# Reordering VectorE's work in the token tiles of a chunked state-space scan: score matrix ahead of the state's input, gate of a finished tile after the read of the inter-tile product

## The edit

In each token tile VectorE makes the state's input `xdte` after the score matrix of the tile's first group instead of ahead of it. The gate of a finished tile, which stood at that tile's end, now stands in the next tile, behind the read of the first group's inter-tile product into `off`; for the last tile it stays at the end. Both become small functions; no instruction is added or removed, and each keeps its shapes and its semaphores.

```diff
--- before.py
+++ after.py
@@ -2726,16 +2726,23 @@
         dve.wait_ge(S("cum_read"), 1)
         dve.wait_ge(S("scan_exps"), 1)
         dve.wait_ge(S("zs_silu"), TT)
+        def scan_gated(t):
+
+            dve.wait_ge(S("scan_y"), 2 * t + 2)
+            v.tensor_tensor(yt[:, t, :], yt[:, t, :], zs[:, t, :], ALU.mult).then_inc(S("y_gated"), 1)
+
+        def to_state(t):
+
+            if t:
+                dve.wait_ge(S("scan_st"), 2 * t)
+            v.tensor_tensor(heads(xdte[:, :]), heads(xdt[:, :]), per_head(3, t, 0, H1), ALU.mult)\
+                .then_inc(S("xdte_made"), 1)
+
         for t in range(TT):
             if t:
                 dve.wait_ge(S("scan_diag"), 2 * t)
                 dve.wait_ge(S("xdte_made"), t)
                 weighted_x(t)
-            if t < TT - 1:
-                if t:
-                    dve.wait_ge(S("scan_st"), 2 * t)
-                v.tensor_tensor(heads(xdte[:, :]), heads(xdt[:, :]), per_head(3, t, 0, H1), ALU.mult)\
-                    .then_inc(S("xdte_made"), 1)
             for g in range(GROUPS):
                 n = 2 * t + g
                 cols = slice(g * 512, g * 512 + 512)
@@ -2743,10 +2750,14 @@
                 v.tensor_tensor(dec[g][:, :, :], dec[g][:, :, :],
                                 cbm[:, 4 * g + t, :].unsqueeze(1).to_broadcast([P, HG, P]), ALU.mult)\
                     .then_inc(S("scan_m"), 1)
+                if g == 0 and t < TT - 1:
+                    to_state(t)
                 if t:
                     dve.wait_ge(S("scan_off"), n - 1)
                     v.tensor_tensor(heads(off[:, :]), heads(PM[:, 3, :]), per_head(2, t, g), ALU.mult)\
                         .then_inc(S("off_read"), 1)
+                if g == 0 and t:
+                    scan_gated(t - 1)
                 if g and t < TT - 1:
                     log_decays(t + 1)
                 if n == 1:
@@ -2769,8 +2780,7 @@
                         v.tensor_tensor(hst[:, cols], hst[:, cols], PM[:, 3, :], ALU.add).then_inc(S("hst_made"), 1)
                     else:
                         v.tensor_copy(hst[:, cols], PM[:, 3, :]).then_inc(S("hst_made"), 1)
-            dve.wait_ge(S("scan_y"), 2 * t + 2)
-            v.tensor_tensor(yt[:, t, :], yt[:, t, :], zs[:, t, :], ALU.mult).then_inc(S("y_gated"), 1)
+        scan_gated(TT - 1)
         split_tiles("y_ssm", 8, lambda k: col_a[:, C_SSG + k:C_SSG + k + 1], 0)
 
         first, second = slice(0, 512), slice(512, DM)
```

## The program it belongs to

```python
def ssd_scan(xs, dt, a, b_in, c_in, d_skip):
    xdt = xf * dt
    a_cum = cumsum(dt * a)                       # within a chunk, per head
    decay = exp(where(causal, a_cum_l - a_cum_s, -inf))
    cb = einsum("bclgn,bcsgn->bcgls", cc, bc)
    y_diag = einsum("bcgrls,bcsgrp->bclgrp", cb * decay, xdt)
    chunk_states = einsum("bclgn,bcgrl,bclgrp->bcgrpn", bc, exp(a_cum_end - a_cum), xdt)
    h = h * exp(a_cum_end) + chunk_states        # over the chunks, prev is h before the chunk
    y_off = einsum("bclgn,bcgrpn,bcgrl->bclgrp", cc, prev, exp(a_cum))
    return y_diag + y_off + xf * d_skip

y_ssm = rms_norm(y * silu(z_ssm), ssm_norm_gain)
mixed = concatenate([y_attn, y_ssm], -1) @ w_out
```

## The kernel as it stood

| | |
|---|---|
| time, median of 3 runs | 1746.16 us (1744.46 to 1749.25) |
| profiled execution: its own time, its span | 1744.47 us, 1742.8 us |
| busy: TensorE (PE) | 1710.4 us, 98% |
| busy: VectorE (DVE) | 1041.2 us, 60% |
| busy: ScalarE (ACT) | 885.9 us, 51% |
| busy: GpSimd (POOL) | 417.3 us, 24% |
| chain that ended last | PE 90%, DVE 5%, issue 2%, ACT 2%, POOL 1% |
| granted TensorE clock, mean | 0.997 |

### Its profile

How to read it: one execution, slowest core, us unless ns; L and a number is a source line. 1 busy time by engine, 2 the same in 40 slices (tenths; PEclk the granted TensorE clock), 3 DMA queues, 4 the chain that set the end, 5 groups by cost and what they waited for, 6 DMA issues and landing times.

```text
span 1742.8 us, 21223 instructions
## 1 busy us (share of the span) xinstructions
PE 1710.4 (98%) x8271; PEld 1367.7 (78%) x8271; DVE 1041.2 (60%) x1410; ACT 885.9 (51%) x1428; POOL 417.3 (24%) x235
## 2 busy tenths in 40 slices
PE   7999999999999999999999999998999999999997
PEld 5888777778787867876888888888866798888886
DVE  6611576685977357954455565596457245565488
ACT  4324665557545253255564545456676356363553
POOL 0443322123245233433400000104410340010100
PEclk9999999999999999999999999999999999999999
DMA  8524322221232321311277775782220247776695
GB/s 315 208 94 121 97 61 61 74 65 58 73 118 64 129 72 55 110 67 37 76 214 185 178 186 153 155 213 82 91 72 1 97 141 168 196 153 188 145 216 134
DMA packets 108223, 214.48 MB, mean 123 GB/s; under 512 B 6777, under 2 KB 8958, under 8 KB 108126
## 3 DMA queue, kind: packets, MB, share of 16 engines
q1 hardware_dynamic: 88062, 173.32, 30.1%
q0 software_dynamic: 20064, 39.85, 13.5%
HBM read 205.88 MB, written 2.10 MB: 119 GB/s over the span
## 4 chain that ended last, share of the span: by engine, by line
PE 90%; DVE 5%; issue 2%; ACT 2%; POOL 1%; DMA 0%; SPq 0%; DVEq 0%; ACTq 0%; POOLq 0%
PE PDT L825 10%; PE PDT L827 10%; PE PDT L826 10%; PE PDT L814 7%; PE PDT L816 7%; PE PDT L815 7%; PE PM L1022 5%; PE PM L1017 5%; PE PM L1015 5%; PE PM L1197 2%; PE PM L1471 2%; PE PDT L1432 2%; PE PM L1432 2%; PE PM L1164 1%; PE PM L1224 1%
## 5 line engine op out<-in xcount | busy, mean ns | idle before, releaser
L2259 POOL TENSOR_TENSOR wlo<-wraw,whi 128x512 fp32r<-128x512 f32 (+5 forms) x112 | 325.2, 2920 | 633.7 <-ACT whi L1633 458.4
L825 PE MATMUL PDT<-hhi,whi 128*128 128x512 f32 x796 | 312.3, 392 | 0.6 <-POOL wlo L2259 0.6
L827 PE MATMUL PDT<-hhi,wlo 128*128 128x512 f32 x796 | 310.2, 390 | 0.0
L826 PE MATMUL PDT<-hlo,whi 128*128 128x512 f32 x796 | 310.1, 390 | 0.0
L2956 DVE TENSOR_TENSOR wlo<-wraw,whi 128x2048 fp32r<-128x2048 f32 x82 | 187.9, 2291 | 197.1 <-ACT whi L1751 197.0
L1751 ACT ACTIVATE whi<-wraw 128x2048 fp32r<-128x2048 f32 x82 | 157.1, 1916 | 260.8 <-PE PM L1022 122.5
L814 PE MATMUL PDT<-whi,hhi 128*128 128x512 f32 (+1 forms) x592 | 233.3, 394 | 1.1 <-DVE hlo L2691 0.6
L816 PE MATMUL PDT<-whi,hlo 128*128 128x512 f32 (+1 forms) x592 | 227.9, 385 | 0.0
L815 PE MATMUL PDT<-wlo,hhi 128*128 128x512 f32 (+1 forms) x592 | 227.8, 385 | 0.0
L1633 ACT ACTIVATE whi<-wraw 128x2048 fp32r<-128x2048 f32 (+3 forms) x71 | 129.2, 1820 | 175.3 <-PE PDT L816 75.5
L2386 POOL DMA_DIRECT2D wraw<-in_mlp_w x38 | 49.4, 1301 | 542.2 <-DMA wraw<-in_mlp_w 476.4
(11 more groups left out here) (424 smaller groups left out, 2861.0 us busy)
## 6 DMA issues: line engine op xcount, KB each, us to landing
wraw<-in_mlp_w SPq DMA_DIRECT2D x72, 1024.0 KB, 5.2
wraw<-in_mlp_w POOLq DMA_DIRECT2D x38, 1024.0 KB, 8.8
wraw<-in_w_in SPq DMA_DIRECT2D x26, 1024.0 KB, 5.0
wraw<-in_even_w_in SPq DMA_DIRECT2D x16, 1024.0 KB, 5.1
w_ada<-in_w_ada SPq DMA_DIRECT2D x11, 1024.0 KB, 13.2
wraw<-in_w_out SPq DMA_DIRECT2D x8, 1024.0 KB, 4.9
swapped<-qk_sb SPq DMA_DIRECT2D x16, 256.0 KB, 7.1
wraw<-in_even_w_out SPq DMA_DIRECT2D x4, 1024.0 KB, 5.0
```

The lines of the kernel that those rows point to most:

```text
L825: mm(bank, sth, hi[:, k0 + k, :], start=start and k == 0, stop=False)
L826: mm(bank, sth, lo[:, k0 + k, :], start=False, stop=False)
L827: last = mm(bank, stl, hi[:, k0 + k, :], start=False, stop=stop and k == 3)
L2259: part = g.tensor_tensor(wlo[base % 2][:, cols], wraw[base % 2][:, cols], fl(whi[base % 2][:, cols]), ALU.subtract)
```

## Expected

The prediction took TensorE to set the time inside the scan, with VectorE nearly as full. Its terms, -1.3 + 0.6 + about 0.7 us, made a change of nearly nothing: 1746 us, range 1743 to 1749.5.

## Measured

About level: a run takes 0.27% more time than it did.

The changed kernel took 1750.83 us (median of 11 runs, 1749.31 to 1752.54), the kernel before 1744.52 us beside it (11 runs). The ratio is 1.0027 with a 95% interval of 1.0018 to 1.0036: slower, by about 4.7 us (the two medians lie 6.3 us apart; single runs of each kernel scatter over 3 to 5 us). The profiled execution took 1749.48 us, with a span of 1747.6 us, 4.8 us longer than before, and all of it lies in the scan: the eviction at 494.65 us, the first after the eight steps, now comes at 499.48, and the steps begin at the same time (first diagonal product at 429.54 instead of 429.49).

A forecast was written before the change was run, and what follows sets the result against it.

The forecast's parts named there:

- TensorE sets the time inside the scan: In the two middle token tiles TensorE is busy 17.63 and 17.68 of 18.50 us, so reordering can give back 1.7 us.
- the earlier score matrix gives back 1.3 us of TensorE's waits: In the scan's middle tiles, TensorE's two waits for the score matrix, 1.3 us together, should go.
- of which 0.6 come back: In the first middle tile, about half of the 1.3 us returns as waits behind an unchanged sum of VectorE work.
- the gate would be late by about 4.1 us: The gate on VectorE ends at 466.3 instead of 462.2 us, with ScalarE's sum of squares, rounding and next exponential behind it.
- ScalarE's second-tile exponential by 1.5 us: After 2.65 us of ScalarE idle time, the exponential of the tile's second group comes about 1.5 us later.
- "about 0.7" us: Term added for the late second-group exponential, delaying a score matrix and log decays that TensorE needs at once.
- strongest way to the other side: ScalarE's delay repeats in both middle tiles and shifts GpSimd's split onto busiest VectorE work: 3 us each, 1752 us.
- "slower": Forecast outcome for the whole kernel, beside faster (0.05) and within 0.3% (0.89); its chance was 0.06.

## Looking back

### Why the prediction was wrong

The forecast was 1746 us (1743 to 1749.5), a change of nearly nothing; the kernel took 1750.83 us, a ratio of 1.0027, still within 0.3% but outside the range. The main cause: putting the gate behind the read of the inter-tile product makes a finished tile's gate end about 5 us later (448.7 instead of 443.7 us in the first middle tile), and ScalarE, whose order is fixed, holds its sum of squares, weight rounding, eviction and next exponential behind it. The exponentials of the second groups then start 1.75 and 2.1 us after their sums are ready, and VectorE, which was busy for 18.24 of the first middle tile's 18.50 us before, stands idle for 1.70 and 2.27 us until it can make the score matrices from them. TensorE in turn waits 1.42 and 1.79 us for these score matrices, and its clock falls after each wait. The two middle tiles grow from 18.50 us each to 20.21 and 20.78 us. With the gate moved alone the kernel took 1749.82 us (ratio 1.0024); with the score matrix ahead of the state's input alone, 1746.24 us (1.0008, interval 0.9999 to 1.0017).

Point by point:

- That TensorE sets the time inside the scan: not so in the first middle tile. There the chain that ended last, followed back from the last instruction to what released each step, ran on VectorE before the change, and on VectorE and ScalarE after it.
- That the earlier score matrix gives back 1.3 us of TensorE's waits, of which 0.6 come back: the waits for the first groups' score matrices did go, but with that move alone all of it came back as waits for log decays and states. The scan was 0.6 us longer in the trace, not 0.7 shorter; the whole time cannot be told from that of the kernel before.
- That the gate would be late by about 4.1 us and ScalarE's second-tile exponential by 1.5 us: the right mechanism, 2.1 us measured. The step that failed is its price, "about 0.7" us in a sum of "-1.3 + 0.6 + about 0.7". In the trace the gate's move cost about 4 us, the 4.8 us of the whole change less 0.6 to 0.8 for the other move. The price had three faults.
- First, it counted one tile. In the first middle tile ScalarE had 3.34 us idle between the gate and the exponential, the gate came 4.95 us later, and so the exponential came late there as well: by about 1.6 us by this subtraction, 1.5 us measured (452.69 instead of 451.18 us). And VectorE had only 0.26 us idle in that tile to take the delay up. The forecast had this repetition only in its strongest way to the other side, together with GpSimd's shifted split, at 3 us a tile and 1752 us, and gave "slower" a chance of 0.06. That way is the one that came about, with 4.8 us in the trace instead of 6.
- Second, it had no clock in it. TensorE's four sums of log decays behind each wait took 2.04 and 2.05 us instead of 1.04 us, at a granted clock of 0.66 and 0.65 on average: a single product of 0.63 us beside 0.39 us. In the first middle tile this cost the kernel nothing that the trace shows, since the chain lay on VectorE and ScalarE until the next late score matrix, and TensorE would only have waited longer for that. In the second it lengthened the scan by 1.0 us, because TensorE waited for nothing from there to the scan's end.
- Third, GpSimd was left out of the sum. Its split follows ScalarE's rounding, so it too came 5 us later and stretched the first middle tile's second score matrix to 2.15 us (1.60 before) and its log decays to 2.75 us (2.28 before). With the splits held until the log decays were made, TensorE's wait for the first middle tile's score matrix fell from 1.42 to 0.50 us, while the second tile's, 1.79 us in the changed kernel, grew to 2.29 us, on ScalarE's account; the kernel still took 1749.82 us.

Along the chain the 4.8 us of the trace add up as follows. VectorE enters the first middle tile 0.8 us later (443.33 instead of 442.51 us), because the state's input, made later, pushes its skip term and log decays beside GpSimd's first split; with the score matrix ahead of the state's input alone it was the same 0.8 us. From there to the second tile's log decays it is idle for 1.70 + 2.27 = 3.97 us instead of 1.33, which is 2.6 us more. The slower sums in the second tile are 1.0 us. What is left, about 0.4 us, is by difference what the splits stretch VectorE's work more than they did before.

That the gate's lateness acts through ScalarE's order and through the place of GpSimd's split is shown by taking both away: with the gate where the change put it, the sum of squares behind the next exponential and the splits held, the kernel took 1745.85 us (ratio 1.0005, interval 0.9996 to 1.0014). Either edit by itself left 1749.38 and 1749.82 us. With the sum of squares alone moved, the exponential was on time, but the split began at 445.6 us and stretched the work ahead of the state, for which TensorE waited 2.10 us. How much of the loss belongs to ScalarE and how much to the split is not one number: it depends on where the other lands. Since the two edits were not tried on the kernel before, a part of what they give back may be a gain of their own.

In the three kernels with the sum of squares moved, the scan's loss went by where the splits began in the first middle tile: 4.8 us for 445.6 us, 3.1 us for 451.0 us (1747.56 us, ratio 1.0018) and 1.3 us for 459.1 us (1745.85 us). Only in the first of them did TensorE's clock fall as well, so its 4.8 us are not the split's alone.

Which VectorE instructions a split stretches can be read from their operands. With the sum of squares moved behind the next exponential, four of them with both inputs in SBUF took 2.31, 1.69, 1.78 and 1.67 us beside the split; without one beside them they take 1.22, 1.22, 0.68 and 0.69 us. In the changed kernel the read of the product from PSUM into `off`, at 455.82 us and in the middle of a split, took its usual 0.68 us. The Trainium skill, page "SBUF — State Buffer", section "Who interferes with whom", states this: a VectorE instruction with two SBUF inputs contends with a GpSimd instruction that reads SBUF, and one with at most one SBUF input, outside VectorE's 2-port modes, does not. These rows agree.

### What to carry to other kernels

When an instruction is moved later on one engine, follow its semaphore to every engine that waits for it, and there down the fixed order: subtract the idle time up to the next thing that the bottleneck needs, in every iteration and not only the one looked at. Ask which engine the chain lies on there, and not only which is busiest overall: here TensorE was 98% busy, but VectorE had 0.26 us to spare in the first middle tile and as much work in it after the change (18.27 us for 18.24), so its wait of 1.70 us went into that tile, which took 1.71 us longer. On TensorE a new wait may cost more than its length, since the clock can fall behind it: the products behind each of two waits took 1.0 us longer, which cost time only where TensorE was on the chain. Work on an engine off the path that stretches another's (here GpSimd's splits beside VectorE) belongs into the sum too, since its start moves with whatever releases it.

### What the runs showed of the hardware that was not expected

TensorE's granted clock fell after waits of 1.42 and 1.79 us in the changed kernel, 1.44 and 1.71 us with the gate moved alone, 2.10 us with the sum of squares moved, and 2.29 us with the splits held (0.80 on average over the 7.5 us around it). It stayed at 1.00 after two waits of 1.50 us with the sum of squares moved and the splits begun when the exponential ended, and after two of 0.79 us with the sum of squares moved and the splits held until the log decays were made. So the length of a wait alone did not decide it in these runs; what did was not tested.
